# Sample attention with all sequences compressed in one pass

### Which function is being tuned?

```python
def cmp_branch(c):                       # c: 0 keys, 1 values
    past = cache_kv[page_table, :, layer, c].reshape(B, past_len, N_KV, N_HD)
    segs = concat([cmp_segments(past, w_cmp[c]), cmp_segments(kv[:, :, c], w_cmp[c])])
    return cmp_blocks(segs, b_cmp[c])    # 32 rows, stride 16, to one
...
p_cmp = masked_softmax(q . ck, cmask)
o_cmp = p_cmp . cv
imp = sum(p_cmp, heads of the group) @ cmp_to_slc_matrix(nc, ns)
score = where(allowed, imp + FORCE_BONUS * forced, -inf)
top_s, idx = lax.top_k(score, 16)        # 16 of 17 blocks of 64 keys
o_slc = masked_softmax(q . k[idx]) . v[idx]
o_win = masked_softmax(q . k_window) . v_window      # 512 past keys and the new ones
o = g0 * o_cmp + g1 * o_slc + g2 * o_win
```

### What does the change do?

In the front, GpSimd's queue copies every page that the table names into a scratch tensor in memory, in the order of the sequences, so that later loads need no table. The prompt's compression works with the halves of the weights side by side, one matmul for each half of the partitions (one key head each), and the halves' sums are added on VectorE. The sample's attention no longer loops over whole sequences: it first compresses the keys and values of all eight, four at a time, with 256 columns per matmul; it computes the compressed softmax and the block choice of all eight at once; and then it goes through the eight sequences, unrolled, with the keys of the next one transposed before the last one's weights and values. The penalty of the block left out and the window's mask are added by matmuls into the scores' banks, gate over sum is applied to the weights themselves, and plain transposes take the place of the diagonal matrices. Minus and plus lines of the same function are set apart below; left out are allocations, semaphores and the copies out of the banks.

```diff
+            pool.wait_ge(s_pages, 16)
+            for b in range(NB):
+                for j in range(NPG):
+                    page = pool.value_load(m.pages[0:1, b * NPG + j:b * NPG + j + 1], min_val=0, max_val=a.cache_kv.shape[0] - 1)
+                    pool.dma_start(m.kv_lin[b, j], a.cache_kv[bass.ds(page, 1)].rearrange("n r l c g d -> r (n l c g d)")).then_inc(s_lin, 16)
...
+            sp.dma_start(m.pages[:, :], a.page_table.rearrange("(o b) n -> o (b n)", o=1)).then_inc(s_pages, 16)
...
-            sp.wait_ge(m.s_pages, 16)
-            load_k, load_v = sample_loader(sp, m, a)
-            load_k(0, 0)
-            load_v(0, 0)
+            for b in range(4):
+                load_cmp_rows(sp, m, b)
...
-            pe.wait_ge(s_wc, 64)
-            pe.wait_ge(s_zr, 3)
-            rows = lambda i: m.bank[4][(1 - i) * 64:(1 - i) * 64 + NC_P + 1, 0:128]
+            pe.wait_ge(s_wc, 128)
             for i in range(2):
-                pe.matmul(rows(i), m.ones[:, 0:NC_P + 1], m.bcmp_row[:, i * 128:(i + 1) * 128], start=True, stop=False)
-            for r in range(CMP):
-                for i in range(2):
-                    last = pe.matmul(rows(i), m.kT[:, i, r:r + CST * NC_P + 1:CST], m.wc[:, i * CMP + r, :],
-                                     start=False, stop=(r == CMP - 1))
+                for r in range(CST):
+                    for g in range(2):
+                        last = pe.matmul(m.bank[4 + g][:, i * CST:(i + 1) * CST], m.wc[g * HD:(g + 1) * HD, i, r, :],
+                                         m.kT[g * HD:(g + 1) * HD, i, r:r + CST * NC_P + 1:CST], start=(r == 0), stop=(r == CST - 1))
             last.then_inc(s_c, 1)
             fill(6)
-            pe.wait_ge(s_ce, 1)
-            pe.matmul(m.bank[5][:, 0:NC_P + 1], ccp[64:64 + NC_P + 1, :], m.ident[64:64 + NC_P + 1, 64:64 + NC_P + 1],
-                      start=True, stop=True).then_inc(s_ct, 1)
+            pe.wait_ge(s_ck, 1)
...
-            def compress(b):
-                pe.wait_ge(s_te, 7 * b + 6)
-                rows = lambda i: m.bank[2][(1 - i) * 64:(2 - i) * 64, 0:128]
                 for i in range(2):
-                    pe.matmul(rows(i), m.ones[:, 0:64], m.bcmp_row[:, i * 128:(i + 1) * 128], start=True, stop=False)
-                for r in range(CMP):
-                    for i in range(2):
-                        last = pe.matmul(rows(i), kT[:, i * PAST + r:i * PAST + r + CST * 63 + 1:CST], m.wc[:, i * CMP + r, :],
-                                         start=False, stop=(r == CMP - 1))
-                last.then_inc(s_c, 1)
...
+def sample_groups():
+    names = [("cmp", i, h, n) for h in range(2) for i in range(2) for n in range(8)]
+    names += [("key", 0, f) for f in range(3)] + [("cv", 0), ("cv", 1), ("pen", 0)]
+    for b in range(NB):
+        if b + 1 < NB:
+            names += [("key", b + 1, f) for f in range(3)]
+        if b > 0:
+            names += [("p", b - 1, f) for f in range(4)]
+    names += [("p", NB - 1, f) for f in range(4)]
+    index = {name: i for i, name in enumerate(names)}
+    on_act = []
+    for name in names:
+        on_act.append({"cmp": name[-1] % 2 == 0, "key": name[-1] != 1, "p": name[-1] % 2 == 0, "cv": name[-1] == 0, "pen": True}[name[0]])
+    count = []
+    for i in range(len(names)):
+        count.append((sum(on_act[:i + 1]), i + 1 - sum(on_act[:i + 1])))
+    return index, on_act, count
+def load_cmp_rows(eng, m, b):
+    eng.dma_start(m.stage[b % 4][:, :, :], m.kv_lin[b, :, :, 0:256].rearrange("j r c -> r j c")).then_inc(m.s_stage[b % 4], 16)
+def attend_sample(nc, m, a):
...
+        kc = [sb(f"sa_kc{i}", [128, 4, PAST]) for i in range(2)]
+        flat = [t[:, :, :].rearrange("p b n -> p (b n)") for t in kc]
+        ks = flat[0][:, 0:PAST + WIN]
+        pt = flat[0][:, PAST + WIN:PAST + WIN + 15 * 128].rearrange("p (o c) -> p o c", c=128)
+        s = [flat[1][:, p * SW:(p + 1) * SW] for p in range(2)]
+        win = [sb(f"sa_winkv{p}", [128, WIN // 128, 256]) for p in range(3)]
...
+            def load_win(b):
+                sp.dma_start(win[b % 3][:, :, :], a.cache_win_kv[0, b].rearrange("(w r) k g d -> r w (k g d)", r=128)).then_inc(s_win[b % 3], 16)
+            def load_slc(b):
+                sp.dma_start(m.stage[b % 4][:, :, :], m.kv_lin[b, :, :, 256:512].rearrange("j r c -> r j c")).then_inc(m.s_stage[b % 4], 16)
+            load_win(0)
+            load_win(1)
+            load_win(2)
+            for b in range(4, NB):
+                sp.wait_ge(s_tr, index["cmp", 1, 0, 2 * (b - 4) + 1] + 1)
+                load_cmp_rows(sp, m, b)
+            for b in range(4):
+                sp.wait_ge(s_tr, index["cmp", 1, 1, 2 * b + 1] + 1)
+                load_slc(b)
             load_branch_weights(sp, m, a, m.wb0, 0)
+            for b in range(3, NB):
+                sp.wait_ge(s_pv, b - 2)
+                if b + 1 < NB:
+                    load_slc(b + 1)
+                load_win(b)
...
+            def cmp_keys(i, h):
+                for n in range(8):
+                    bank = claim("cmp", i, h, n)
+                    b = 4 * h + n // 2
+                    if i == 0 and n % 2 == 0:
+                        pe.wait_ge(m.s_stage[n // 2], 16 * h + 16)
                     for j in range(4):
+                        last = pe.transpose(bank[:, j * 128:(j + 1) * 128], m.stage[n // 2][:, n % 2 * 4 + j, i * 128:(i + 1) * 128],
+                                            m.ident[:, :])
+                    last.then_inc(s_tr, 1)
+            def compress(i, h):
+                taken("cmp", i, h, 7)
+                if i == 1 and h == 0:
+                    pe.wait_ge(s_new, 2)
+                for r in range(CST):
+                    for g in range(2):
+                        rows = kc[i][g * HD:(g + 1) * HD, :, :].rearrange("p b (n r) -> p b n r", r=CST)[:, :, :, r]
+                        last = pe.matmul(m.bank[4 + 2 * i + g][:, h * 256:(h + 1) * 256], m.wc[g * HD:(g + 1) * HD, i, r, :], rows,
+                                         start=(r == 0), stop=(r == CST - 1))
+                last.then_inc(s_c, 1)
+            def keys(b):
+                for f in range(3):
+                    bank = claim("key", b, f)
+                    if f == 0:
+                        pe.wait_ge(m.s_stage[b % 4], 48 + 16 * (b // 4))
+                    elif f == 2:
+                        pe.wait_ge(s_win[b % 3], 16 * (b // 3) + 16)
+                    for j in range(4):
+                        src = m.stage[b % 4][:, f * 4 + j, 0:128] if f < 2 else win[b % 3][:, j, 0:128]
+                        last = pe.transpose(bank[:, j * 128:(j + 1) * 128], src, m.ident[:, :])
+                    last.then_inc(s_tr, 1)
+            def scores(b):
+                taken("key", b, 2)
+                if b > 0:
+                    pe.wait_ge(s_exw, b)
+                else:
+                    pe.wait_ge(s_blk, 4)
+                for g in range(2):
+                    pe.matmul(m.bank[6][g * HD:(g + 1) * HD, :], query(b, g), ks[g * HD:(g + 1) * HD, PAST:], start=True, stop=False)
+                pe.matmul(m.bank[6][:, 0:TS], idb[:, :], wmask[:, :], start=False, stop=True).then_inc(s_sw, 1)
+                if b > 0:
+                    pe.wait_ge(s_exs, b)
                 for i in range(2):
+                    if b == 0 and i == 1:
+                        pe.wait_ge(s_pen, 1)
+                    for g in range(2):
+                        pe.matmul(m.bank[4 + i][g * HD:(g + 1) * HD, :], query(b, g), ks[g * HD:(g + 1) * HD, i * 512:(i + 1) * 512],
+                                  start=True, stop=False)
+            def penalties(b):
+                for i in range(2):
+                    o = b * 16 + i * 8
+                    last = pe.matmul(m.bank[4 + i][:, :], penT[:, :], idb[:, o:o + 8].unsqueeze(2).to_broadcast((128, 8, 64)),
+                                     start=False, stop=True)
+                last.then_inc(s_ss, 1)
+            def weights(b):
+                pe.wait_ge(s_p, b + 1)
+                for f in range(4):
+                    bank = claim("p", b, f)
+                    if f < 3:
+                        o = (0, 512, W0)[f]
+                        for j in range(4):
+                            last = pe.transpose(bank[:, j * 128:(j + 1) * 128], s[b % 2][:, o + j * 128:o + (j + 1) * 128], m.ident[:, :])
+                    else:
+                        pe.wait_ge(s_gc, 1)
+                        pe.transpose(bank[0:64, 0:128], s[b % 2][:, PAST:W0], m.ident[:, :])
+                        pe.transpose(bank[0:64, 128:256], s[b % 2][:, W0 + WIN:SW], m.ident[:, :])
+                        last = pe.transpose(bank[0:NBLK, 256:384], pc[:, b, :], m.ident[:, :])
+                    last.then_inc(s_tr, 1)
+            def values(b):
+                taken("p", b, 3)
+                parts = [(m.stage[b % 4][:, o, 128:256], pt[:, o, :]) for o in range(8)]
```

(266 more changed lines are left out.)

272 lines of the change are left out of this document (66 added, 206 removed).

### Where does the old version spend its time?

One profiled execution on the slowest core, in us unless ns is written; L12 is line 12 of the kernel. 1 busy time (PEld: TensorE's weight loads), 2 busy tenths in 40 slices (PEclk: granted clock), 3 DMA queues, 4 the chain that ended last, 5 costly groups with the idle time before them and its releaser, 6 DMA issues. The chain is left out here.

```text
span 1733.6 us, 23758 instructions
## 1 busy us (share of the span) xinstructions
PE 1664.1 (96%) x8884; PEld 797.0 (46%) x8884; DVE 523.6 (30%) x1279; ACT 294.7 (17%) x662; POOL 39.3 (2%) x85
## 2 busy tenths in 40 slices
PE   8999999999999799889999999999999999999996
PEld 5556546667788676443333333333333333333332
DVE  4512342443333311333131322222222313132223
ACT  2302212343323220001010010101010101001011
POOL 2000011000000000100000000000000000000000
PEclk9999998999999999869999999999999999999998
DMA  7323445234433082179999999999999999999995
GB/s 240 135 84 113 134 151 97 87 143 110 120 112 114 21 199 90 67 296 402 416 420 417 419 417 418 418 416 419 417 419 417 418 418 417 419 417 419 417 419 224
DMA packets 142413, 489.34 MB, mean 282 GB/s; under 512 B 18478, under 2 KB 60834, under 8 KB 109536
## 3 DMA queue, kind: packets, MB, share of 16 engines
q1 hardware_dynamic: 140282, 481.73, 72.1%
q0 software_dynamic: 2032, 6.95, 1.2%
q10 hardware_dynamic: 54, 0.05, 0.0%
HBM read 481.55 MB, written 11.28 MB: 284 GB/s over the span
## 5 line engine op out<-in xcount | busy, mean ns | idle before, releaser
L1955 PE MATMUL bank<-wring,ex_xe 128*64 128x512 f32 x2048 | 453.8, 595 | 0.0
L1955 PEld LDWEIGHTS bank<-wring,ex_xe 128*64 128x64 f32 x2048 | 141.2, 137 | 306.4 <-issue 304.2
L2031 DVE TENSOR_TENSOR acc<-acc,bank 128x512 f32<-128x512 f32 (+1 forms) x198 | 121.1, 679 | 502.3 <-PE bank L1932 502.3
L1980 PE MATMUL bank<-wring,ex_atT 128*64 128x512 f32 x1024 | 226.8, 595 | 0.0
L1980 PEld LDWEIGHTS bank<-wring,ex_atT 128*64 128x64 f32 x1024 | 70.7, 137 | 133.3 <-issue 127.9
L2002 ACT ACTIVATE ex_oht<-bank 128x320 f32<-128x320 f32 x32 | 14.0, 437 | 572.2 <-PE bank L1964 572.2
L1917 PE MATMUL bank<-xn,ex_oh 128*64 128x512 f32 (+1 forms) x396 | 98.7, 617 | 2.8 <-DVE ex_oh L2020 2.8
L1932 PE MATMUL bank<-ex_ys,ex_oht 64*128 64x512 f32 x396 | 93.9, 606 | 0.8 <-ACT ex_ys L1989 0.8
L954 PE MATMUL bank<-uT,w_slots 128*128 128x320 f32 x256 | 79.3, 457 | 1.2 <-ACT zf L1092 1.2
L2054 DVE TENSOR_SCALAR ex_gt<-bank 128x512 f32<-128x512 f32 x32 | 22.1, 692 | 162.8 <-PE bank L1955 162.8
L1559 PE MATMUL bank<-zf,w_branch 128*128 128x320 f32 x256 | 69.1, 433 | 0.8 <-PEq L1271 0.8
(11 more groups left out here) (483 smaller groups left out, 1581.4 us busy)
## 6 DMA issues: line engine op xcount, KB each, us to landing
wring<-w_gu SPq DMA_DIRECT2D x128, 2048.0 KB, 17.9
wring<-w_dn SPq DMA_DIRECT2D x64, 2048.0 KB, 16.7
w_slots<-w_in SPq DMA_DIRECT2D x11, 2048.0 KB, 8.0
ns_pa<-cache_kv SPq DMA_DIRECT2D x64, 192.0 KB, 2.6
w_slots<-w_in SPq DMA_DIRECT2D x4, 1024.0 KB, 7.7
new_C_s<-state_ce POOLq DMA_DIRECT2D x4, 1024.0 KB, 5.1
ns_pb<-cache_kv SPq DMA_DIRECT2D x64, 64.0 KB, 1.9
w_branch<-w_branch_m SPq DMA_DIRECT2D x4, 1024.0 KB, 9.6
```

What stands on the lines that cost most here:

```text
L1955: last = pe.matmul(half(2 + gu, h), xe[:, k % 4, k // 4, :], m.wring[:, k // 2, o:o + H], start=False, stop=(k == KD - 1))
L1980: last = pe.matmul(half(4, h), atT[:, k % 4, k // 4, :], m.wring[:, 4 + k // 4, o:o + H], start=(k == 0), stop=(k == 7))
L2031: dve.tensor_tensor(part, part, m.bank[SCATTER_BANKS[r]][0:n, :], ALU.add).then_inc(s_acc, 1)
```

### What were the times without the change?

| what | value |
|---|---|
| median of 3 runs | 1736.33 us (1734.81 to 1744.55) |
| the profiled execution | 1735.35 us, span 1733.6 us |
| TensorE (PE) busy | 1664.1 us, 96% of the span |
| VectorE (DVE), ScalarE (ACT), GpSimd (POOL) busy | 523.6, 294.7, 39.3 us |
| front, 0 to 258 us; prompt's attention, 258 to 404 us | PE busy 254.3 and 142.3 us |
| sample's attention, from 404 us | the merge's first matmul is at 616.7 us |
| experts, 734 to 1723 us | DMA share 0.99, 406 GB/s |

### Faster or slower?

The kernel now needs 1.1% less time.

The changed kernel takes 1719.22 us (median of 4 runs, 1716.57 to 1723.12) against 1736.69 us for the kernel before in the same comparison: a ratio of 0.9893, with a 95% interval of 0.9855 to 0.993. It is faster, by 17.5 us or 1.1%, where 48 us were forecast, and it lies above the forecast range of 1662 to 1712 us.

A forecast was written before the change was run, and what follows sets the result against it. TensorE was taken to set the pace in the sample attention: head 62 us, turns 96 and tail 4 make 162 instead of 207, about 50 less; with 4 us front loss, 1736 - 50 + 4 = 1690; predicted 1688 us, 1662 to 1712.

The forecast's parts named there:

- the price of the compression: Head of the sample's attention: a pair of matmuls on two row halves, 256 columns, about 0.45 us; 64 pairs 29 us.
- The second term: Front: the page-by-page cache copy, 16.8 MB, makes weight chunks land late, taken as 4 us of loss.
- The third term: Sample's attention: turns left per sequence, 12 us each, about 2 us of it waiting for ScalarE; eight 96 us, tail 4 us.
- what the transposes cost: Sample's attention: 0.13 us each, 128 in the head 17 us; per turn 12 key transposes 1.6 us, 15 weight transposes 2.0 us.
- that the prompt's attention stays: Prompt's attention: its compression stays about the same.
- what follows moves up almost as it is: After the sample's attention: what follows moves up as it is, with no gain or loss of its own.

### Why was the prediction wrong?

Forecast were 1688 us, 1662 to 1712; measured were 1719.22 us, after 1736.69. The step that failed is the price of the compression. The prediction took the two matmuls on the two halves of the rows as one pair that costs 0.45 us for 256 columns, from a pair in the prompt's attention whose columns were neighbours, and so 29 us for 64 pairs. The changed kernel took 56.2 us, 27 us more. This is the main cause of the small gain: the compression picks every sixteenth of the 32-bit keys, so its moving columns lie 64 bytes apart, and they stream at half the rate. With the columns laid side by side by the copies out of the banks, and nothing else changed, a compression of four sequences fell from 14.05 to 7.18 us, which is 0.45 us for a pair as forecast, and the kernel from 1719.22 to 1689.35 us (a few of these 30 us are the front's, which varied). The record of a matmul of 256 columns fell from 605 to 376 ns. The Trainium skill's page "SBUF — State Buffer" (section "Door 1: The DMA port swizzle") says that SBUF has lines of 16 bytes and that each access which crosses to a new line pays a penalty. This case agrees that the stride costs time; the size of a line no run here shows. In the kernel before, the same strided keys were the weights of the matmul, and the compression weights its moving columns; the change swapped them, and with them the side that bears the stride. The prediction counted matmuls and columns and did not look at that.

The second term was the loss in the front, where the pages are copied, put at 4 us for weight chunks that land late. It was 9.9 us in the profiled execution: 16.8 MB of page copies raised the DMA share of the first 50 us from 0.74 to 0.97, TensorE waited 6.6 us for a weight chunk, and the first matmuls after the wait ran at the lower of the two clocks (1.2 GHz; granted 0.50 from 67.2 to 74.0 us). With the copies issued from 85 us on, and nothing else changed, the front ended at 249.4 us, where it ended at 249.2 us before the change, and the kernel took 1710.26 us. The mechanism had been named; the size was taken too small, and it varies: 3.4 us in the profiled run in which only the columns were laid side by side.

The third term, the turns in which the sequences are attended one after the other, was eight times 12 us and a tail of 4 us; measured were 93.6 us with the tail. The sum was nearly right for a wrong reason. The prediction's 12 us were 10 us of work and 2 us in which the values wait for ScalarE. A turn without a wait for a window takes 10.1 us: TensorE is busy for 8.6 us of it and waits 1.3 us for ScalarE. But four of the eight turns in the changed kernel took 13.2 to 13.6 us, because the window for the next keys was asked for behind 1 MB of selected rows and came 2.7 to 2.8 us late, a wait that the prediction did not have. With the window loaded first, besides the contiguous columns and the later copies, the waits of 12.7 us went, the turns fell from 99.4 to 82.1 us, and the kernel from 1693.2 to 1672.06 us.

The rest held: that TensorE sets the pace in the sample's attention, in its first part at least (busy for 82.7 of the 88 us from 415 to 503 us; 67.7 of 92 us in the turns), what the transposes cost (0.11 to 0.13 us each), that the prompt's attention stays (153.2 and 154.1 us) and that what follows moves up almost as it is (1116.9 and 1120.6 us). With the compression at its forecast size the sample's attention takes 161.4 us and the kernel 1689.35 us, where 162 and 1688 us were predicted; but 13.0 us of unforeseen waits for windows are in it, which make up for turns priced too high, so that the agreement is partly luck.

What stays open: the contiguous columns save 30 us alone, the later copies 9 us alone, and both together 26 us (1693.2 us). The profiled executions show the smaller front loss and the longer turns, but no trace explains the whole distance to the 1680 us that the two savings would give if they added up.

### What carries over to other kernels?

When a change moves an operand from the weight side of a matmul to the moving side, look at its stride before counting columns: a price measured on neighbouring columns holds only for those. If a strided order is needed, make it in the copy out of the bank, which had to be made anyway and here cost the same. And look at what a short wait is behind in its queue: here swapping two loads took 12.7 us of waits away, and 4.6 us more came with a higher granted clock (0.98 instead of 0.88).

### What did the runs show of the hardware?

- Moving columns of 32-bit floats 64 bytes apart in SBUF stream at half the rate of neighbours: 32 matmuls of 256 columns on alternating row halves take 14.05 us and 7.18 us. In both cases two row halves run at once, their records starting at most 11 ns apart; a strided matmul by itself was not tried.
- The copies out of the banks cost the same with a 64-byte stride on the reading side as without: 0.60 us on ScalarE and 0.69 us on VectorE for 128 x 512.
- The same page copies of GpSimd's queue made a weight chunk 6.6 us late when they ran from 12 to 84 us, beside the other loads of the start (share 0.97 over the first 50 us), and did not lengthen the front when they ran from 85 to 156 us (share 0.94; its end at 249.4 us, 249.2 us without copies).
- Waits of 2.7 to 4.4 us in each of four turns went with a mean granted clock of 0.88 over the turns; without them it was 0.98, and the turns got shorter by 4.6 us more than the waits themselves.
